# Second layer's query projection as split products, behind the key projection

### Which function is being tuned?

```python
for i in range(DEPTH):
    proj = rms_norm(h, mix_norm_w[i]) @ w_in[i]
    u_ssm = proj[..., :o_ret]
    ...
    s_q = proj[..., o_sb:o_sb + SB_WIDTH]
    s_k = proj[..., o_sb + SB_WIDTH:o_sb + 2 * SB_WIDTH]
    s_v = proj[..., o_sb + 2 * SB_WIDTH:o_sb + 3 * SB_WIDTH]
    ...
    y_a = s5_mixer(u_ssm, ...)
    y_b = retention_mixer(r_q, r_k, r_v, r_g, ...)
    y_c = stick_breaking_mixer(s_q, s_k, s_v)
```

### Which lines change?

In the second layer the key product goes first and stays a full product; the query product follows as a split one, by the new `split_in_cols`, which takes a quarter's high weight and low weight against the high x, and then the high weight against the low x. Its four quarters join the list of those that are cast and subtracted, which grows from 12 to 16. VectorE's order changes: three low parts come first, then one scan group, the products of the next, the low part of x, and then the other 13 low parts between steps of the scans.

```diff
--- before.py
+++ after.py
@@ -173,7 +173,9 @@
 
     for l in range(DEPTH):
         jobs.extend([("in_u", l, 0, kh) for kh in range(2)])
-        for cb in ("sq", "sk", "sv", "rqk", "rvg"):
+        for cb in ("sq", "sk") if l == 0 else ("sk", "sq"):
+            full("in", l, cb)
+        for cb in ("sv", "rqk", "rvg"):
             full("in", l, cb)
         for name, cbs in (("kv", (0, 1)), ("out", (0, 1)), ("kv", (2,)), ("q", (0, 1)), ("kv", (3,)), ("o", (0, 1))):
             for cb in cbs:
@@ -208,8 +210,9 @@
         if l:
             for i in range(NT):
                 rot("bu", l, i)
-        rot("sq", l, 0)
-        rot("sq", l, 1)
+        first = "sk" if l else "sq"
+        rot(first, l, 0)
+        rot(first, l, 1)
         if l == 0:
             rot("BT", l)
             for i in range(4):
@@ -217,7 +220,7 @@
             for i in range(NT):
                 rot("bu", l, i)
             rot("CT", l)
-        for name in ("sk", "sv", "rqk", "rvg"):
+        for name in ("sq" if l else "sk", "sv", "rqk", "rvg"):
             rot(name, l, 0)
             rot(name, l, 1)
         rot("rT", l, 0)
@@ -581,7 +584,7 @@
 
 
 
-        in_jobs = [k for k in jobs if k[0] == "in" and k[1] and k[2] in ("sv", "rqk", "rvg")]
+        in_jobs = [k for k in jobs if k[0] == "in" and k[1] and k[2] in ("sq", "sv", "rqk", "rvg")]
         release, reads = {}, 0
         for k in jobs:
             name, l = k[0], k[1]
@@ -914,16 +917,12 @@
                     i = in_jobs.index(("in", l, cb, kq))
                     pe.wait_ge(s["in_w_lo"], i + 1)
                     w, w_rest = (x.rearrange("p (k n) -> p k n", k=2) for x in attn_pair(i))
-                    if i == 0:
-                        pe.wait_ge(s["xs_hi_ready"], 2)
                     for t in range(TT):
                         ts = slice(t * P, (t + 1) * P)
                         for k in range(2):
                             x = xs_hi[:, 2 * kq + k, ts]
                             nc.tensor.matmul(banks[t], x, w[:, k, :], start=(kq == 0 and k == 0), stop=False, skip_group_check=True)
                             nc.tensor.matmul(banks[t], x, w_rest[:, k, :], start=False, stop=False, skip_group_check=True)
-                    if i < 4:
-                        pe.wait_ge(s["xs_lo_ready"], kq + 1)
                     for t in range(TT):
                         ts = slice(t * P, (t + 1) * P)
                         for k in range(2):
@@ -931,6 +930,28 @@
                                                   stop=(kq == 3 and k == 1), skip_group_check=True)
                         if kq == 3:
                             done(mm, *keys[t])
+                    if kq < 3:
+                        mm.then_inc(s["in_w_read"], 1)
+
+            def split_in_cols(keys, l, cb):
+
+                banks = [claim(*k) for k in keys]
+                for kq in range(4):
+                    i = in_jobs.index(("in", l, cb, kq))
+                    pe.wait_ge(s["in_w_lo"], i + 1)
+                    w, w_rest = (x.rearrange("p (k n) -> p k n", k=2) for x in attn_pair(i))
+                    pe.wait_ge(s["xs_hi_ready"], 2)
+                    for part, x in ((w, xs_hi), (w_rest, xs_hi), (w, mix_lo)):
+                        if x is mix_lo:
+                            pe.wait_ge(s["xs_lo_ready"], kq + 1)
+                        for c_ in range(4):
+                            dst = banks[c_ // 2][:, 256 * (c_ % 2):256 * (c_ % 2) + 256]
+                            for k in range(2):
+                                mm = nc.tensor.matmul(dst, part[:, k, c_ * P:(c_ + 1) * P], x[:, 2 * kq + k, :],
+                                                      start=(kq == 0 and k == 0 and c_ % 2 == 0 and part is w and x is xs_hi),
+                                                      stop=(kq == 3 and k == 1 and x is mix_lo), skip_group_check=True)
+                            if kq == 3 and x is mix_lo and c_ % 2:
+                                done(mm, *keys[c_ // 2])
                     if kq < 3:
                         mm.then_inc(s["in_w_read"], 1)
 
@@ -1066,13 +1087,17 @@
                 done(mm, "u", l)
                 if l:
                     state_inputs(l)
-                cols_product([("sq", l, 0), ("sq", l, 1)], xT, "in", l, "sq")
+                first = "sk" if l else "sq"
+                cols_product([(first, l, 0), (first, l, 1)], xT, "in", l, first)
                 if l == 0:
                     state_weights_b(l)
                     transposes_of_rows("mem", 0, 1)
                     state_inputs(l)
                     state_weights_c(l)
-                cols_product([("sk", l, 0), ("sk", l, 1)], xT, "in", l, "sk")
+                if l:
+                    split_in_cols([("sq", l, 0), ("sq", l, 1)], l, "sq")
+                else:
+                    cols_product([("sk", l, 0), ("sk", l, 1)], xT, "in", l, "sk")
                 for name in ("sv", "rqk", "rvg"):
                     if l:
                         split_in_rows([(name, l, t) for t in range(TT)], l, name)
@@ -1722,7 +1747,10 @@
                     for i in range(PAIRS):
                         in_w_hi(i)
                 for i in range(2):
-                    evacuate(("sq", l, i), two(sqT, i), DH ** -0.5)
+                    if l:
+                        evacuate(("sk", l, i), two(skT, i))
+                    else:
+                        evacuate(("sq", l, i), two(sqT, i), DH ** -0.5)
                 if l == 0:
                     evacuate(("BT", l), BT.rearrange("p f r s -> p (f r s)"))
                     act.wait_ge(s["hs_ready"], 4)
@@ -1730,8 +1758,14 @@
                         scaled_by_column("mem", 0, i, memT, "mem_norm", 0, bank_free[uses["normT", "mem", 0, i][0]])
                     for i in range(NT):
                         evacuate(("bu", l, i), zone_b[:, i].rearrange("p r s -> p (r s)"))
+                if l:
+                    for i in range(PAIRS, 7):
+                        in_w_hi(i)
                 for i in range(2):
-                    evacuate(("sk", l, i), two(skT, i))
+                    if l:
+                        evacuate(("sq", l, i), two(sqT, i), DH ** -0.5)
+                    else:
+                        evacuate(("sk", l, i), two(skT, i))
                 def attn_w_hi(i):
 
                     m = SPLITS * l + i
@@ -1758,12 +1792,12 @@
                     for k in range(2):
                         nc.scalar.copy(memT_hi[:, 4 * k:4 * k + 4, :], memT[:, 4 * k:4 * k + 4, :]).then_inc(s["mem_hi"], 1)
                 if l:
-                    for i in range(PAIRS, 7):
+                    for i in range(7, 11):
                         in_w_hi(i)
                 for t in range(TT):
                     evacuate(("sv", l, t), sv[:, t, :])
                 if l:
-                    for i in range(7, len(in_jobs)):
+                    for i in range(11, len(in_jobs)):
                         in_w_hi(i)
                 nc.scalar.preload_act_table_set(SILU_SET)
                 for t in range(TT):
@@ -2347,32 +2381,41 @@
                                         ALU.subtract).then_inc(s["xs_lo_ready"], 1)
 
                 if l:
-                    for g in range(2):
-                        scan_in(g)
-                        scan_run(g)
-                        scan_out(g)
-                    in_w_lo(0)
-                    in_w_lo(1)
-                    in_w_lo(2)
+                    for i in range(3):
+                        in_w_lo(i)
+                    scan_in(0)
+                    scan_run(0)
+                    scan_out(0)
+                    scan_products(1)
                     xs_rest()
+                    scan_sums()
+                    in_w_lo(3)
+                    scan_run(1, (0,))
+                    in_w_lo(4)
+                    scan_run(1, (1,))
+                    in_w_lo(5)
+                    scan_back(1, (0,))
+                    in_w_lo(6)
+                    scan_back(1, (1,))
+                    in_w_lo(7)
+                    scan_done(1)
+                    in_w_lo(8)
                     scan_products(2)
-                    in_w_lo(3)
+                    in_w_lo(9)
                     scan_sums()
-                    in_w_lo(4)
+                    in_w_lo(10)
                     scan_run(2, (0,))
-                    in_w_lo(5)
+                    in_w_lo(11)
                     scan_run(2, (1,))
-                    in_w_lo(6)
+                    in_w_lo(12)
                     scan_back(2, (0,))
-                    in_w_lo(7)
+                    in_w_lo(13)
+                    rotary(0)
+                    in_w_lo(14)
+                    in_w_lo(15)
+                    rotary(1)
                     scan_back(2, (1,))
-                    in_w_lo(8)
                     scan_done(2)
-                    in_w_lo(9)
-                    rotary(0)
-                    in_w_lo(10)
-                    in_w_lo(11)
-                    rotary(1)
```

### What did one profiled run look like?

The page is one execution under the profiler, slowest core; times in us unless marked ns, Lnnn a source line. Parts: engine busy times, 40 slices in busy tenths (PEclk is TensorE's granted clock), DMA queues, the critical chain, the costliest instruction groups (busy, mean ns, idle before and its releaser), DMA issues. The chain is left out here.

```text
span 1499.9 us, 19271 instructions
## 1 busy us (share of the span) xinstructions
PE 1464.1 (98%) x7101; PEld 1206.4 (80%) x7101; DVE 1134.1 (76%) x1145; ACT 931.8 (62%) x1306; POOL 59.9 (4%) x70
## 2 busy tenths in 40 slices
PE   7999999999999999998999999999999999999996
PEld 6658798888878878987788888888888888888885
DVE  4986655555445986555798989899898898888995
ACT  4326565544334356655677777777777777777874
POOL 0000000590000000000000000000000000000000
PEclk9999999999999999999999999999999999999998
DMA  9532644555642606533799998999989999899991
GB/s 313 169 112 99 200 155 154 170 177 188 202 162 75 220 20 201 175 104 119 275 361 381 371 379 309 363 375 372 379 309 362 379 363 389 322 349 379 362 386 68
DMA packets 201677, 384.38 MB, mean 256 GB/s; under 512 B 20458, under 2 KB 62186, under 8 KB 201578
## 3 DMA queue, kind: packets, MB, share of 16 engines
q1 hardware_dynamic: 196998, 382.38, 72.4%
q10 hardware_dynamic: 4580, 0.71, 0.3%
HBM read 381.98 MB, written 1.05 MB: 255 GB/s over the span
## 5 line engine op out<-in xcount | busy, mean ns | idle before, releaser
L2091 DVE TENSOR_TENSOR w_lo<-ring,w_hi 128x2048 fp32r<-128x2048 f32 x264 | 590.5, 2288 | 46.2 <-ACT w_hi L1985 45.7
L1985 ACT CAST w_hi<-ring 128x1024 fp32r<-128x1024 f32 x528 | 513.9, 1056 | 3.1 <-PE ps L863 2.9
L861 PE MATMUL ps<-w_hi,x_hi 128*128 128x512 f32 x880 | 348.7, 396 | 1.9 <-DVE x_lo L2743 0.9
L863 PE MATMUL ps<-w_lo,x_hi 128*128 128x512 f32 x880 | 343.1, 390 | 0.0
L862 PE MATMUL ps<-w_hi,x_lo 128*128 128x512 f32 x880 | 342.4, 389 | 0.0
L861 PEld LDWEIGHTS ps<-w_hi,x_hi 128*128 128x128 f32 x880 | 165.3, 188 | 36.4 <-issue 3.6
L863 PEld LDWEIGHTS ps<-w_lo,x_hi 128*128 128x128 f32 x880 | 165.1, 188 | 35.3
L862 PEld LDWEIGHTS ps<-w_hi,x_lo 128*128 128x128 f32 x880 | 165.5, 188 | 32.4
L861 PE MATMUL ps<-w_hi,h_hi 128*128 128x512 f32 x440 | 171.9, 391 | 0.5 <-ACT zone_s L2024 0.5
L863 PE MATMUL ps<-w_lo,h_hi 128*128 128x512 f32 x440 | 171.5, 390 | 0.0
L862 PE MATMUL ps<-w_hi,h_lo 128*128 128x512 f32 x440 | 171.2, 389 | 0.0
(11 more groups left out here) (366 smaller groups left out, 2009.1 us busy)
## 6 DMA issues: line engine op xcount, KB each, us to landing
ring<-in_w_expert_gu SPq DMA_DIRECT2D x320, 512.0 KB, 6.3
ring<-in_w_expert_down SPq DMA_DIRECT2D x176, 512.0 KB, 7.0
ring<-in_w_in SPq DMA_DIRECT2D x44, 512.0 KB, 4.9
ring<-in_w_dense_gu SPq DMA_DIRECT2D x88, 256.0 KB, 3.2
ring<-in_w_cross_kv SPq DMA_DIRECT2D x32, 512.0 KB, 4.1
ring<-in_w_expert_gu SPq DMA_DIRECT2D x64, 256.0 KB, 5.4
ring<-in_w_dense_down SPq DMA_DIRECT2D x22, 512.0 KB, 4.8
ring<-in_w_out SPq DMA_DIRECT2D x16, 512.0 KB, 3.8
```

The source lines that it names most:

```text
L861: nc.tensor.matmul(dst, x, w, start=first, stop=False, skip_group_check=True)
L863: return nc.tensor.matmul(dst, x, w_rest, start=False, stop=last, skip_group_check=True)
L1985: nc.scalar.copy(w_hi[:, (p * JOBS_P + i) % STAGES_E, :], slot_of(BASE + i)).then_inc(s["hi_ready"], 1)
L2091: v.tensor_tensor(w_lo[:, st:st + 2, :], ring[:, s0:s0 + 2, :], w_hi[:, st:st + 2, :].bitcast(F32), ALU.subtract).then_inc(s["lo_ready"], 1)
```

### How fast was the old version?

| what | value |
|---|---|
| median of 3 runs | 1505.09 us (1503.62 to 1505.93) |
| profiled execution, its own time | 1501.73 us |
| its span | 1499.9 us |
| mean granted TensorE clock | 0.994 of full speed |
| TensorE busy | 1464.1 us, 98% |
| VectorE busy | 1134.1 us, 76% |
| ScalarE busy | 931.8 us, 62% |
| stretch 467 to 481 us | PE 14.00 of 14.00 us, DVE 12.46, ACT 8.64 |
| stretch 481 to 495 us | PE 14.00 of 14.00 us, DVE 12.80, ACT 1.19 |
| stretch 495 to 528 us | PE 33.00 of 33.00 us, DVE 31.29, ACT 12.70 |

### Faster or slower?

Change in run time: +0.68%.

| | before | after |
|---|---|---|
| median | 1505.47 us (1503.62 to 1505.93, 4 runs) | 1515.49 us (1513.76 to 1516.27, 4 runs) |
| ratio of the times | | 1.0068, 95% interval 1.0056 to 1.008 |
| profiled execution, its own time | 1501.73 us | 1513.76 us |
| span | 1499.9 us | 1511.9 us |
| mean granted TensorE clock | 0.994 | 0.990 |

The kernel became 10.0 us slower. The last line of the table is the changed stage: 527.72 less 467.31 before, 538.52 less 469.31 after, a growth of 8.8 us. The profiled execution of before lay 3.7 us under its median, that of after 1.7 us under its own. So the two traces differ by 12.0 us: 2.0 lie ahead of the changed stage, 8.8 in it and 1.2 behind it. The 2.0 us arise before 184 us, in the first layer, whose instructions are the same in both; from there to the changed stage both traces take 285.8 us.

What follows compares the result with a forecast made beforehand. TensorE was taken to bound the kernel at the change, with VectorE nearly as full. Cheaper matmuls less the standstill for the low x ended the stage 6.7 us later: 1505.1 + 6.7 = 1511.8 us, range 1508.0 to 1515.5.

Steps and rivals of the forecast that it cites:

- The matmuls' worth: Second layer's query product: 13.95 us of full product removed, four quarters of 24 matmuls (11.5 us) added, a gain of 2.4 us.
- The wait: Second layer, after the key product and 16 query matmuls: TensorE stands still 9 us, until VectorE's low x at 492.3.
- The later low parts: VectorE's low parts after the low x stay about a quarter ahead of TensorE; nothing added for them.
- TensorE's speed behind the wait: Rest of the split query from 492.3: 8 matmuls 1.0 us, three quarters 8.6 us, to 501.9; slower only in upper range.
- The twelve quarters of the other products: Second layer's other split products, after the query: they keep their 32.5 us and end at 534.4, 6.7 us later.
- Nothing behind takes the delay up: Behind the changed stage no idle time absorbs the delay, as TensorE is busy 98% of the span.
- The strongest way to the other side: Low x arrives by 483.2, casts and scan being shorter than counted; only the 2.4 us gain is left: 1502.7 us.

### Why was the prediction wrong by a third?

The main cause of the measured 10.0 us is that TensorE stood still for 9.06 us in the new query product. A split product multiplies each float32 operand in two parts, a rounded high part and the low part that is left; the product needs the low part of its input x, and VectorE wrote it only behind three low parts of weights, a whole scan group and four products of the next. VectorE also began 5.7 us later than before the change, as its first work now waited for ScalarE's casts. After the standstill TensorE ran 4.1 us at half clock. The stage from the first full product of key or query to the transposes of the rotated rows grew from 60.4 to 69.2 us. With the first scan group left out of VectorE's work it took 58.1 us and the kernel 1502.63 us. What the change adds to these 58.1 us is 9.2 us from the standstill, counted from start to start of the matmuls around it (9.06 us of them idle), and 1.9 us from the half clock: 69.2 in all.

Point by point:

- **The matmuls' worth.** Forecast: 13.95 us of full query product go, 96 matmuls at 0.12 us, 11.5 us, come, a gain of 2.4 us. Measured: 2.3 us (60.4 less 58.1), with the scan group out of the way. Held.
- **The wait.** Forecast: 9 us, from VectorE's late start at ScalarE's casts, one scan group and four products. Measured: 9.06 us, and VectorE's times were those forecast plus the 2.0 us by which this trace runs late from the first layer, within 0.2 us (first quarter of the low x at 494.2, against 492.3 forecast). Held.
- **The later low parts.** Forecast: they stay ahead of TensorE. TensorE waited for nothing from 494.35 to 538.52. Held.
- **TensorE's speed behind the wait.** This step failed. The forecast took the query's other 8 matmuls and three quarters (a quarter is 256 of the weight's 1024 rows, 24 matmuls), 9.6 us in all, at the full rate right after the standstill. It named a slower TensorE for the upper side of the range and put it at nothing in the sum. Measured: 11.5 us (494.35 to 505.85), so the term was 1.9 us too small. The granted clock fell to 0.50 at about 488.3, within the standstill of 485.3 to 494.35, and came back at about 498.5. With matmuls repeated through the standstill the clock stayed at 1.00 in the stage, which was 1.8 us shorter. The Trainium skill ("TensorE: Matmul & The Clock Gate", section "Why this matters for your kernels") says that a longer idle gap between bursts of matmuls sends the clock back to half. By that rule this standstill had to cost more than its own length; the trace agrees, with 0.50 granted from 491 to 498.5 us.
- **The twelve quarters of the other products.** Forecast: 32.5 us as before. Measured: 32.7 us (505.85 to 538.52). The 32.5 were counted from the end of the last full matmul, which overlaps the first split one; from start to start it is 32.9 us before the change. A slip of 0.2 us in the sum.
- **Nothing behind takes the delay up.** Held. From the start of the transposes to the last one of a normalised row it takes 166.6 us after and 166.8 before.
- **The strongest way to the other side**, the low x there in time and 1502.7 us, did not come about. Its price was about right: 1502.63 us with the scan group left out. That the two agree to 0.1 us is luck, as that kernel's ten runs lie between 1501.02 and 1504.75.

The sum was 6.7 us; with the 1.9 us of half clock and the 0.2 us it is 8.8, as in the traces, against 10.0 in the medians. The result of 1515.49 us lies at the very top of the range that was given, 1508.0 to 1515.5. The last 1.2 us are not settled. They are within what traces differ by where the code is the same: the part behind the last normalised-row transpose, which no kernel changed, took between 804.9 and 806.8 us in six traces, 806.8 in that of after and 805.4 in that of before.

There is no sign that the change costs anything ahead of its stage, though that stage began later in all five traces of changed kernels than in the one of before. In the four kernels other than the one after the change, what the stage and the part behind it grew by in the traces lies within 0.6 us of what the medians grew by. The trace of before was one of the fastest executions of its kernel.

Is it the split product or the order? With the scan steps spread evenly between the low parts, and all the work kept, the stage took 58.4 us and the kernel 1506.19 us against 1505.35 before, ratio 1.0007 (0.9997 to 1.0016). So about 9 of the 10.0 us are the order's. Four more low parts still cost VectorE 4.9 us. In that kernel they pushed scan work behind the transposes, where TensorE then waited 1.6 us for VectorE to take retention scores out of PSUM and lost about 1.6 us more to a half clock (0.57 from 541 to 545 us). The 2 us won were gone.

It isn't only the one wait either. With the low x moved forward alone, TensorE waited 7.14 us for the next thing behind the scan, the fourth quarter's low weights, and the kernel took 1512.57 us.

### What carries over to other kernels?

When a product begins to need what a second engine makes, write down for each of its inputs when that engine will have it, in its program order, and not only how much work there is: here the same work in another order was worth 9 us. Look at what its first piece waits for as well: an engine that could do other work first is idle until then. Move every input that stands behind the long block, not the first alone. And price a standstill of TensorE of 7 to 9 us, as they were measured here, with its own length plus the half clock behind it, here about 2 us, unless there is useful work to fill it.

### What did the runs show of the hardware?

- A standstill of 9.06 us, and one of 7.14 us, brought the granted clock to half, and it stayed there for 4.1 us of matmuls after the first and 4.6 us after the second; each cost about 2 us (1.9 and 2.1). Dense work up to 1.37 us before the low x came kept it at 1.00.
- A half clock can follow a short wait too. With the scan steps spread, TensorE waited 1.64 us and was thinly used from 538 to 541 us (1.36 us busy of 3.00), and the clock was 0.57 in the four microseconds after, which the waits' list doesn't show. In the kernel with repeated matmuls it was 0.50 from 556 to 558 us, where TensorE had been busy 1.78 us of the 2.00 from 553 to 555 and had waited 0.22 us at most. What brought it down there is open.
- Six executions of nearly the same code began the second layer's products at 467.31 to 470.68 us, in traces whose first layers have the same work. All of that difference arises before 185 us: from the first transpose of a normalised row (181.5 to 184.9 us) to these products all six take 285.7 to 285.8 us. A difference of 2 us between two traces says nothing until the stage is named in which it arises.
